# Order within a row of the paired attention: outputs and turning ahead of the new scores

**Trace summary.** The page is one execution under the profiler, slowest core; times in us unless marked ns, Lnnn a source line. Parts: engine busy times, 40 slices in busy tenths (PEclk is TensorE's granted clock), DMA queues, the critical chain, the costliest instruction groups (busy, mean ns, idle before and its releaser), DMA issues.

```text
span 3209.3 us, 44579 instructions
## 1 busy us (share of the span) xinstructions
PE 3158.3 (98%) x17592; PEld 2701.5 (84%) x17592; DVE 1333.6 (42%) x2571; ACT 1193.6 (37%) x2116; POOL 1336.7 (42%) x865
## 2 busy tenths in 40 slices
PE   8999999999999999999999999999999999999998
PEld 7887888898888988888888889888988898798887
DVE  7675533124330445645353304331155655353311
ACT  5454322233222344554432223322344554443221
POOL 4442444443444343452344444444533254334443
PEclk9999999999999999999999999999999999999999
DMA  4221233332323241231223332333332122123332
GB/s 159 79 66 47 86 105 93 99 111 74 97 89 106 82 133 54 67 102 57 79 79 101 94 95 86 100 101 101 112 107 67 54 86 86 59 73 105 98 98 68
DMA packets 80942, 285.28 MB, mean 89 GB/s; under 512 B 8928, under 2 KB 11360, under 8 KB 80480
## 3 DMA queue, kind: packets, MB, share of 16 engines
q1 hardware_dynamic: 79728, 278.59, 29.1%
q10 hardware_dynamic: 1008, 3.84, 0.3%
HBM read 280.30 MB, written 2.10 MB: 88 GB/s over the span
## 4 chain that ended last, share of the span: by engine, by line
PE 90%; DVE 4%; POOL 2%; ACT 2%; issue 1%; DMA 0%; ACTq 0%; DVEq 0%; POOLq 0%
PE bank L269 22%; PE bank L271 22%; PE bank L270 22%; PE bank L277 4%; PE bank L278 4%; PE bank L279 4%; PE bank L1426 3%; POOL wlo L263 2%; PE bank L1399 2%; PE bank L1411 1%; PE bank L3320 1%; DVE m_xbc L2126 1%; PE bank L3294 1%; PE bank L567 1%; ACT whi L249 1%
## 5 line engine op out<-in xcount | busy, mean ns | idle before, releaser
L263 POOL TENSOR_TENSOR wlo<-raw,whi 128x1024 fp32r<-128x1024 f32 (+3 forms) x775 | 1215.3, 1583 | 1549.5 <-ACT whi L249 1515.4
L269 PE MATMUL bank<-hhi,whi 128*128 128x512 f32 x2080 | 824.8, 397 | 12.6 <-DVE wlo L263 10.9
L270 PE MATMUL bank<-hlo,whi 128*128 128x512 f32 x2110 | 822.2, 390 | 0.0
L271 PE MATMUL bank<-hhi,wlo 128*128 128x512 f32 x2080 | 811.2, 390 | 0.0
L249 ACT ACTIVATE whi<-raw 128x1024 fp32r<-128x1024 f32 (+2 forms) x502 | 500.4, 1030 | 345.2 <-PE bank L271 283.2
L269 PEld LDWEIGHTS bank<-hhi,whi 128*128 128x128 f32 x2080 | 391.3, 188 | 94.3 <-issue 16.3
L270 PEld LDWEIGHTS bank<-hlo,whi 128*128 128x128 f32 x2110 | 397.0, 188 | 81.0 <-issue 1.0
L271 PEld LDWEIGHTS bank<-hhi,wlo 128*128 128x128 f32 x2080 | 390.9, 188 | 83.0
L269 PE MATMUL bank<-ff_ahi,whi 128*128 128x512 f32 x660 | 256.7, 389 | 0.0
L271 PE MATMUL bank<-ff_ahi,wlo 128*128 128x512 f32 x660 | 256.7, 389 | 0.0
L270 PE MATMUL bank<-ff_alo,whi 128*128 128x512 f32 x630 | 245.1, 389 | 0.0
(11 more groups left out here) (430 smaller groups left out, 5608.3 us busy)
## 6 DMA issues: line engine op xcount, KB each, us to landing
raw<-wstream SPq DMA_DIRECT2D x508, 512.0 KB, 3.5
raw<-wstream SPq DMA_DIRECT2D x20, 256.0 KB, 2.6
xa_v<-memT ACTq DMA_DIRECT2D x2, 1024.0 KB, 5.0
outT<-x SPq DMA_DIRECT2D x4, 512.0 KB, 2.8
raw<-wstream SPq DMA_DIRECT2D x4, 420.0 KB, 4.4
x<-xT ACTq DMA_DIRECT2D x2, 512.0 KB, 7.8
x<-xT SPq DMA_DIRECT2D x2, 512.0 KB, 8.0
consts<-consts SPq DMA_DIRECT2D x1, 1004.0 KB, 6.7
```

The costliest lines, as they stand in the source:

```text
L263: last = g.tensor_tensor(h.lo[:, o:o + step], h.raw[:, o:o + step], h.hi[:, o:o + step].bitcast(F32), ALU.subtract)
L269: t.matmul(out, l[0], r[0], start=start, stop=False)
L270: t.matmul(out, l[0], r[1], start=False, stop=False)
L271: return t.matmul(out, l[1], r[0], start=False, stop=stop)
```

**Timings so far.**

- time before, median of 3 runs: 3209.89 us (3209.39 to 3211.18)
- the profiled execution: 3210.59 us, span 3209.3 us
- granted TensorE clock over the span: 0.997
- TensorE busy: 3158.3 us (98%)
- VectorE busy: 1333.6 us (42%)
- ScalarE busy: 1193.6 us (37%)
- GpSimd busy: 1336.7 us (42%)
- chain that ended last: TensorE 90%, VectorE 4%, GpSimd 2%, ScalarE 2%, issue 1%

**Reference program.**

```python
def dilated_branch(q, k, v, window, dilation, slopes):
    ...
    scores = jnp.einsum('brhnqd,brhnkd->brhnqk', qb, kk,
                        preferred_element_type=jnp.float32) * (ATT_HEAD_DIM ** -0.5)
    ...
    scores = scores + alibi[None, None, :, None]
    scores = jnp.where(valid[None, None, None], scores, -jnp.inf)
    m = jnp.max(scores, axis=-1)
    p = jnp.exp(scores - m[..., None])
    den = jnp.sum(p, axis=-1)
    num = jnp.einsum('brhnqk,brhnkd->brhnqd', p, vv.astype(jnp.float32))
```

**Change tried.** Within a row the order is other, on three engines. TensorE: outputs of pair g-2, turning of pair g-1, then the scores of pair g, then the fillers. ScalarE: both copies of the turned pair, then both exponentials of the new pair, where the two kinds alternated, an exponential first. VectorE: the inverse sums of pair g-1, the finishing of pair g-2, then bias and maximum of pair g. The instructions, their shapes and their buffers are the same, and the fillers come last in a row as before.

```diff
     def pe(self, others, per_unit):
         for now, turn, out, fillers in self.pairs(per_unit):
-            if now:
-                self.pe_scores(now[0])
             for i in out:
                 self.pe_out(i)
             for i in turn:
                 self.pe_turn(i)
+            if now:
+                self.pe_scores(now[0])
             for _ in range(fillers):
                 next(others, None)
         run(others)
...
     def act(self, others, per_unit):
         for now, turn, _, fillers in self.pairs(per_unit):
-            for n in range(2):
-                for i in now[n:n + 1]:
-                    self.act_exp(i)
-                for i in turn[n:n + 1]:
-                    self.act_keep(i)
+            for i in turn:
+                self.act_keep(i)
+            for i in now:
+                self.act_exp(i)
             for _ in range(fillers):
                 next(others, None)
         run(others)
...
     def dve(self, others, per_unit, finish):
         k, v = self.k, self.k.nc.vector
         for now, turn, out, fillers in self.pairs(per_unit):
-            for i in now:
-                self.dve_scores(i)
             for i in turn:
                 self.dve_weights(i)
             for i in out:
...
                     finish(g, k.bank[self.bank(g)][:, 0:width], self.sums(g)[1])
+            for i in now:
+                self.dve_scores(i)
             for _ in range(fillers):
                 next(others, None)
         run(others)
```

**After the run.** Slower: a run takes 0.51% more time than it did.

The changed kernel takes 3226.85 us (median of 5 runs, 3224.13 to 3231.29) against 3209.89 us before: 17 us slower, ratio 1.0051 with a 95% interval of 1.0041 to 1.0062. The profiled execution has a span of 3225.9 us against 3209.3 us. The time lies outside the predicted range of 3201 to 3222 us, on the slow side.

A forecast was written before the change was run, and what follows sets the result against it. The prediction took TensorE, busy 98% of the span, to set the time. It put seams at 0 to -4 us and waits at +3 to +7 us, wrote their sum as +1 us, and forecast 3211 us, range 3201 to 3222.

The forecast's parts named there:

- the strongest way to end slower: VectorE's lateness reaches most rows of the memory part, some 12 per layer at half a microsecond or more: 3222 us.
- What bounds the kernel: Over the whole span TensorE sets the time, busy 98% of it, and hardly waits in the rows of attention.
- results that come sooner gain nothing: In the rows of attention, an order that only brings results sooner can gain nothing; no gain expected.
- The seams between kinds of matmul: On TensorE, where one kind of matmul follows another: 0 to -0.04 us in each of some 90 rows, 0 to -4 us.
- The slack between scores and turning: Between a pair's scores and its turning, slack shrinks from about 10.8 to some 6 us; work needs about 4.5, no wait.
- The lateness of VectorE's fillers: VectorE's fillers come 1 to 2.6 us later; TensorE's waits for memory operands and banks grow: +3 to +7 us with new ones.
- some new ones: New TensorE waits, unplaced and unpriced singly, counted with about 1 us at six places within +3 to +7 us.

**Why the prediction was wrong.**

The prediction said 3211 us, no change that can be told, with 3222 us as the strongest way to end slower; the kernel took 3226.85 us against 3209.89, 17 us more.

**The main cause.** The new order puts TensorE's scores of a new pair behind the outputs and turning of the older ones, so VectorE gets them some 2 us later in a row, while the dense steps of TensorE that follow start when they did. On VectorE and ScalarE everything that serves those dense steps stands behind the pair's bias, maximum and exponential, so it comes late by as much, and TensorE waits for it. In the one row of each layer in which TensorE goes over to the memory's first product (the 25th of 36 with scores), ScalarE's first such step came 6.1 us after the row's start instead of 4.15, and TensorE's wait grew from 1.84 to 3.67 us. With the new order in this one row of each of the two layers the kernel took 3215.76 us (95% interval of the ratio 1.0006 to 1.0025), 5.8 us over the kernel before; with the new order in all rows but the last 12 with scores of each layer it took 3212.92 us, so about 14 of the 17 us arise in those 12. With three of the late steps put ahead of the pair in that row, the wait fell from 3.67 to 0.29 us, 1.62 us of it returned three steps later, where the pair's work again stood ahead, and the kernel took 3223.88 us, 3 us less than the change and hardly more than the scatter of the two.

**The sum that replaces the prediction's.** In the profiled executions the span grew by 16.6 us. Gaps between dense matmuls that grew by over 0.1 us with a wait make 14.2 us, 7.1 in each layer, and one wait in each layer, for another of the memory's low operands (`xa_mlo`), became 0.6 us shorter: 13.0 us. The 10.2 us more at half clock cost about 4 us. The shorter seams (the gaps where one kind of matmul follows another) give back about 1.6 us. Some 1.2 us are left, in gaps too small to name.

**The prediction's own sum does not come out.** It had 0 to -4 us for the seams and +3 to +7 us for the waits. The middles of these give +3 us, and it wrote +1. With one microsecond at each of six places and new waits besides, +3 was also too low an end for the second term. This alone would not have reached 17 us.

**What bounds the kernel: right.** The prediction took TensorE to set the time. It was busy for 98% of the span before and after, and nearly all of the added time stands as waits and slower matmuls on it. That results that come sooner gain nothing was not tested by itself.

**The seams between kinds of matmul: right.** It put them at 0 to -0.04 us in a row, 0 to -4 us in all. Nearly every row without a new wait shows -0.02 us; the row with 512 keys takes 3.89 us between fillers instead of 3.90. The outputs now start 0.12 us behind the last filler, where the scores, with 64 rows of the array, started 0.21 us behind it. The Trainium skill (TensorE: Matmul & The Clock Gate, "Step-by-step: what each phase is for") says that a weight load is pulled ahead of a running matmul if the row groups don't conflict or if it goes to the background buffer; the trace agrees as to the load of the outputs, which starts at 1358.14 us, 0.11 us ahead of their first matmul and while the filler runs. The load of the scores, by contrast, starts only with them (1352.85 us, both).

**The slack between scores and turning: right.** The slack is the time between the scores of a pair and TensorE's need of its exponentials. The prediction let it shrink from 10.8 us to some 6, against 4.5 us of work, and foresaw no wait. In the trace before it was 10.0 us (1353.9 to 1363.9), and in the kernel after it is some 6.2, against 3.6 us of work (1362.0 to 1365.6). The conclusion held: the trace has no wait there.

**The lateness of VectorE's fillers: right in kind, mis-sized.** The prediction named it, put the fillers (the steps that serve the dense work) 1 to 2.6 us late, and gave the two waits for the memory's operands and banks about 1 us more at six places, with some new ones, +3 to +7 us in all. The delay was in that range (1.9 us in the row where TensorE goes over to the memory). But the waits grew by 10.9 us. The two that were named grew by 5.6 us (5.9 to 9.6 and 3.3 to 5.2), close to the 6 us that it gave them. Three others, 5.3 us in all, had not been there: for banks that ScalarE empties (`xa_v`, 3.0), for the first scores of retention (1.3) and for retention's gated output (1.0). The step that failed is the listing of who may be late: only waits that the profile before already showed were placed and priced, and only VectorE's steps were looked at; the "some new ones" had neither place nor price. The same delay stands on ScalarE's queue, and places where TensorE had not waited before became waits. The prediction's strongest way to the slow side, half a microsecond in each of some 12 rows of a layer, was near in size but not in shape: six rows of each layer hold the loss, 0.3 to 3.5 us each, half clock included.

**The granted clock: left out.** The sum has no term for it, and about 4 of the 17 us are its. In the changed kernel the clock fell to 0.50 (1.2 GHz) right behind the wait of 3.67 us, from 1309.0 us on, for 3.4 us, and in the second layer from 2558.3 us on, within the wait of 3.68 us, for 6.8 us. A third fall came 0.7 us behind a wait of 2.61 us in the first layer. The kernel before had no such fall at these places, behind waits of 1.8 us. The Trainium skill (TensorE: Matmul & The Clock Gate, "What's actually happening") says that the gate goes by how busy TensorE has been recently, and that it passes half or all of the pulses. The trace agrees with both: 0.50 and 1.00 are the levels, and in the attention every fall came within a wait of TensorE or less than 2 us behind one. A wait's length by itself does not decide it here. With the old order in the last 12 rows the same wait was 2.9 us in both layers, and the clock fell there in the second one alone; in the kernel before it fell behind a wait of 1.65 us in the first layer and not behind the same wait in the second.

**Whether one engine's order is to blame: neither.** With TensorE's new order alone the kernel took 3250.86 us, with that of VectorE and ScalarE alone 3237.65 us, with both 3226.85 us. In the first, copies of the turned pair stand behind exponentials whose scores come later, and TensorE waits for them too (2.0 us in the first mixer). In the second, bias and maximum stand behind outputs that TensorE makes after the scores, and the first late step came 6.5 us after the row's start. The joint change has neither and keeps what the halves have in common, the late pair. How the further 24 and 11 us of the halves divide among their waits and the half clock (20.5 and 27.3 us in the layers' attention, against 13.6) was not taken apart.

**What to carry to other kernels.**

When a step is moved back within a row on the engine that sets the time, look at every in-order queue that starts its row with the answer to that step: all that stands behind it there is late by as much, also what has nothing to do with it. Price this not by the waits that the profile shows, but by the slack of each thing handed back, on all engines; what has less slack than the delay can become a new wait. A wait of TensorE that grows can also bring the half clock, which here cost 1.5 us more in one layer and 2.5 in the other. It doesn't do so in every execution, so compare the granted clock of the executions before a few microseconds are put down to a cause.

**What the runs showed of the hardware that was not expected.**

A stretch at half clock in the layers' attention lasted 3.4 us, or 6.8 us, in every trace, and cost about 1.5 us of each 3.4: 16 dense matmuls of 256 columns ran in it at 0.21 us each instead of 0.12. The 64-row scores behind a 128-row filler cost 0.09 us over the filler's own pace (0.21 against 0.12 us from start to start), and their weight load started only with them; the 128-row outputs behind the same filler cost nothing, and their load started 0.11 us ahead of them.

The kernel with the new order in one row of each layer took 3209.68 to 3217.43 us in ten executions, with granted clocks of 0.998 down to 0.995; all ten are the same program.
